# The sums of the second down weights: when GpSimd begins their transfers

### Which function is being tuned?

```python
h = h + concat([o_a, o_b, o_c]) @ w_out                      # end of "mixer 2" (attention)
u = rms_norm(h, ln_ffn) @ w_up                               # the second up products
c = conv_b + sum(conv_w[j] * shifted(u, j) for j in range(3))
gate, val = split(c, 2, axis=-1)
h = h + (silu(gate) * val) @ w_down                          # the second down products
```

### Which lines change?

The twelve transfers of the second block leave mixer 2. GpSimd issues the six of T1 and T3 after the last norm before the second up products, the three of T2 after the first `gate_sums`, and the three of T4 after the second. Their order between groups changes with it: all three groups of one sum follow one another.

```diff
-ADD_AFTER = ((9, 12, 15, 18, 20, 23, 25, 27, 29, 32, 35, 38), (8, 11, 14, 17, 20, 23, 26, 29, 32, 35, 38, 41))
+ADD_AFTER = (9, 12, 15, 18, 20, 23, 25, 27, 29, 32, 35, 38)
...
-                        if normed_units in ADD_AFTER[mx.b]:
-                            sums_added(mx.b, *ADD_ORDER[ADD_AFTER[mx.b].index(normed_units)])
+                        if mx.b == 0 and normed_units in ADD_AFTER:
+                            sums_added(0, *ADD_ORDER[ADD_AFTER.index(normed_units)])
...
+            def sums_of_groups(d, *names):
+
+                for name in names:
+                    for g in range(GROUPS):
+                        sums_added(d, g, name)
...
             norm(3, False)
+            sums_of_groups(1, "T1", "T3")
             gate_sums(0, first=True)
-            with pool.Fori(1, N_MIXED) as q:
+            sums_of_groups(1, "T2")
+            gate_sums(1)
+            sums_of_groups(1, "T4")
+            with pool.Fori(2, N_MIXED) as q:
                 gate_sums(q)
```

### Where does the old version spend its time?

One profiled execution on the slowest core, in us unless ns is written; L12 is line 12 of the kernel. 1 busy time (PEld: TensorE's weight loads), 2 busy tenths in 40 slices (PEclk: granted clock), 3 DMA queues, 4 the chain that ended last, 5 costly groups with the idle time before them and its releaser, 6 DMA issues.

```text
span 1268.7 us, 22131 instructions
## 1 busy us (share of the span) xinstructions
PE 1254.4 (99%) x7684; PEld 1142.8 (90%) x7684; DVE 949.8 (75%) x1732; ACT 729.0 (57%) x1437; POOL 512.3 (40%) x578
## 2 busy tenths in 40 slices
PE   8999999999999999999999999999999999999998
PEld 7999978989999988889999999889889999887887
DVE  6687765799988878884566778457987777789754
ACT  5666744545555556656667778435455555556452
POOL 5576781256655500126788866310121313000000
PEclk9999999999999999999999999999999999999999
DMA  7699732335444467522377953232323333565221
GB/s 232 223 202 235 170 92 100 99 132 202 165 132 165 142 239 217 141 76 76 67 159 139 166 105 89 95 103 90 100 83 93 103 98 99 197 242 166 68 99 67
DMA packets 145607, 173.45 MB, mean 137 GB/s; under 512 B 25420, under 2 KB 111643, under 8 KB 145522
## 3 DMA queue, kind: packets, MB, share of 16 engines
q1 hardware_dynamic: 129600, 145.15, 35.8%
q0 software_dynamic: 15920, 27.18, 12.1%
q10 hardware_dynamic: 2, 0.00, 0.0%
HBM read 170.22 MB, written 39.85 MB: 166 GB/s over the span
## 4 chain that ended last, share of the span: by engine, by line
PE 88%; DVE 6%; POOL 2%; ACT 1%; DMA 1%; issue 1%; ACTq 0%; DVEq 0%; POOLq 0%
PE ps L2844 13%; PE ps L2845 13%; PE ps L2846 13%; PE ps L2963 6%; PE ps L2970 6%; PE ps L2965 6%; PE ps L3096 3%; PE ps L3100 3%; PE ps L3098 3%; PE ps L3140 3%; PE ps L3142 3%; PE ps L3141 3%; PE ps L3058 2%; DVE w_lo L2393 2%; PE ps L3046 1%; PE ps L3047 1%
## 5 line engine op out<-in xcount | busy, mean ns | idle before, releaser
L2844 PE MATMUL ps<-h_hi,w_hi 128*128 128x256 f32 (+1 forms) x748 | 238.3, 319 | 0.0
L2845 PE MATMUL ps<-h_lo,w_hi 128*128 128x256 f32 (+1 forms) x748 | 237.4, 317 | 0.0
L2846 PE MATMUL ps<-h_hi,w_lo 128*128 128x256 f32 (+1 forms) x748 | 237.2, 317 | 0.0
L2963 PE MATMUL ps<-w_hi,h_hi 128*128 128x384 f32 (+2 forms) x512 | 162.6, 328 | 0.0
L2965 PE MATMUL ps<-w_hi,h_lo 128*128 128x384 f32 (+2 forms) x512 | 157.9, 319 | 0.0
L2846 PEld LDWEIGHTS ps<-h_hi,w_lo 128*128 128x128 f32 x748 | 142.6, 191 | 9.6
L2844 PEld LDWEIGHTS ps<-h_hi,w_hi 128*128 128x128 f32 x748 | 142.6, 191 | 9.1 <-DVE h_lo L2140 0.3
L2845 PEld LDWEIGHTS ps<-h_lo,w_hi 128*128 128x128 f32 x748 | 142.7, 191 | 8.5
L1281 POOL TENSOR_TENSOR w_lo<-w_raw,w_hi 128x384 fp32r<-128x384 f32 (+2 forms) x114 | 120.5, 1131 | 26.9 <-ACT w_hi L1524 26.7
L2970 PE MATMUL ps<-w_lo,h_hi 128*128 128x384 f32 (+2 forms) x512 | 101.5, 319 | 0.0
L3140 PE MATMUL ps<-w_hi,st_hi 128*128 128x512 f32 x252 | 98.6, 391 | 0.5 <-DVE st_lo L2404 0.2
(11 more groups left out here) (327 smaller groups left out, 3338.9 us busy)
## 6 DMA issues: line engine op xcount, KB each, us to landing
w_raw<-in_w_up_dram SPq DMA_DIRECT2D x25, 1024.0 KB, 5.3
w_raw<-in_w_in_dram SPq DMA_DIRECT2D x69, 256.0 KB, 4.1
w_raw<-in_w_gate_dram SPq DMA_DIRECT2D x11, 1024.0 KB, 5.3
down_sums<-in_w_down_dram SPq DMA_DIRECT2D x18, 512.0 KB, 5.9
down_sums<-in_w_down_dram SPq DMA_DIRECT2D x36, 256.0 KB, 6.0
down_sums<-in_w_down_dram POOLq DMA_DIRECT2D x12, 768.0 KB, 8.3
down_sums<-down_sums POOLq DMA_DIRECT2D x12, 768.0 KB, 8.7
w_raw<-in_w_out_dram SPq DMA_DIRECT2D x8, 1024.0 KB, 5.1
```

What stands on the lines that cost most here:

```text
L2844: pe.matmul(out_, s_hi, m_hi, start=first and n == 0, stop=False, skip_group_check=True)
L2845: pe.matmul(out_, s_hi, m_lo, start=False, stop=False, skip_group_check=True)
L2846: mm = pe.matmul(out_, s_lo, m_hi, start=False, stop=last and n == len(pairs) - 1, skip_group_check=True)
L2963: pe.matmul(bank, h_hi[:, kb0 + i, tok], hi[:, i, :], start=half == 0 and i == 0, stop=False, skip_group_check=True)
```

### How long did it take before?

| what | value |
|---|---|
| median of three runs | 1268.55 us (1266.91 to 1269.29) |
| the profiled execution's own time | 1270.42 us |
| its span in the trace | 1268.7 us |
| TensorE (PE) busy | 1254.4 us (99%) |
| VectorE (DVE) busy | 949.8 us (75%) |
| ScalarE (ACT) busy | 729.0 us (57%) |
| GpSimd (POOL) busy | 512.3 us (40%) |
| the chain that ended last | PE 88%, DVE 6%, POOL 2%, ACT 1%, DMA 1% |
| transfers of the software queue (q0) | 27.18 MB, 12.1% of 16 engines' span |

### Faster or slower?

The edit hardly moved the run time (+0.40%).

With the change the kernel takes 1273.26 us (median of 8 runs, 1271.57 to 1274.75); beside it the kernel before took 1267.99 us (8 runs, 1266.24 to 1269.99). The ratio is 1.0040, with a 95% interval of 1.0029 to 1.0051: slower by some 5 us. The profiled execution took 1273.45 us, its span is 1271.7 us.

The account below looks back on a forecast made before the run. The prediction took TensorE to bound the kernel at both places, so GpSimd's time counts only where TensorE runs dry behind it. Sum: 1268.55 - 1.25 = 1267.3 us, range 1263.8 to 1270.3 us.

Parts of the forecast that it names:

- The gain in mixer 2: Mixer 2: of twelve issues moved away, 15 us in all, only 1.25 us was forecast to come back.
- that one issue: Mixer 2: the one GpSimd issue found on the chain that ended last, between a prob step and a qk_rs step, 1.25 us.
- the other eleven issues: Mixer 2: GpSimd issues said to pass while TensorE has other work, counted as nothing.
- TensorE's two idle pieces there: Late in mixer 2: 0.61 + 0.58 = 1.2 us of TensorE idle, taken as about the bound for what can come back.
- The issues are free: Second up products: six issues (7.5 us) fit GpSimd's 40.5 us gap, three (3.8 us) its 17 us gap; T4's fall later.
- the DMA engines are only 0.26 busy there: New place, 875 to 960 us: the mean DMA share before the change, given as the reason the transfers fit.
- the transfers have room: New place: the moved transfers fit on the DMA engines, though shared with weight loads that gate sums wait for; no cost added.
- The rival: Up products: T2 and T4 transfers delay loads, TensorE waits some 2 us each, 1271.3 us; slower by over 0.2%: chance 0.14.

### Why was the prediction wrong?

The prediction was 1267.3 us: one issue of 1.25 us taken off the chain in mixer 2, and nothing to pay at the new place. The kernel took 1273.26 us, against 1267.99 us before. Below, a burst is a set of adding transfers issued one right behind the other: the six of T1 and T3 at the head of the second up products, the three of T2 behind the first gate sums, the three of T4 behind the second. A gate sum is GpSimd's sum of loaded up weights for one of the eight mixed pairs, which TensorE multiplies next. "Nearly empty" transfers move 8 of 512 columns.

- **The gain in mixer 2** came as forecast: mixer 2 went from 272.28 to 271.02 us, 1.26 us. Compared matmul by matmul in the two traces, TensorE's lead over the kernel before grows from 0.2 us at 730 us to 1.3 us at 739 us (times of the kernel before), where that one issue had stood on the chain; elsewhere in mixer 2 no more than 0.2 us came back, so the other eleven issues had indeed passed while TensorE had other work. No run put the one issue back alone, and the transfers' traffic left mixer 2 with it. That TensorE's two idle pieces there also made 1.2 us was luck: one of them, 0.61 us, is still there after the change.
- **"The issues are free" on GpSimd** was right: with all twelve issues in the new places, but 8 of 512 columns moved by each, the kernel took 1266.86 us, and TensorE had no wait in the up products.
- **The step that failed** is the one from "the DMA engines are only 0.26 busy there" to "the transfers have room". The prediction said that the transfers share these engines with the loads that the gate sums wait for, but its sum put the delay of these loads at nothing. A share over 85 us says nothing of the moments at which a load must come. The change starts six transfers of 768 KB at once at the head, then three, then three. The DMA share was 0.98 from 862 to 902 us (0.24 before) and 1.09 from 950 to 960 us, where T4's three run. The loads beside them took up to 14.9 us in place of 5.1 (1024 KB) and 11.9 us in place of 3.9 (512 KB).
- **The main cause of the outcome** is the transfers' traffic, begun in bursts: with all twelve nearly empty, 6.4 us of the 1273.26 come back. The largest part is T4's burst, over the second load for the third mixed pair of up weights. That load of 512 KB took 11.9 us where two like it took 3.9 us before; the gate sum, the splitting of weights into high and low parts and TensorE followed it in a row, and TensorE stood still for 3.0 us. With T4's three transfers nearly empty and all others full, the kernel took 1268.19 us, so 5.1 us of the loss hang on them.
- **The other bursts make it worse.** The head's six transfers held one load of up weights, of 1024 KB, to 14.9 us on the chain (5.1 us with all transfers nearly empty) and cost 1.6 us by themselves (1268.48 against 1266.86 us). With the other bursts there, the head's bytes cost 3.8 us (1273.26 against 1269.48 us) and T2's 2.4 us (against 1270.83 us): without the head's the load under T4's burst took 10.4 us and TensorE waited 1.5 us, without T2's 9.4 and 0.7 us. T2 and T4 alone cost 2.6 us; the head and these together cost 6.4 us. VectorE was busy 9.8 of 10 us from 900 to 930 us, which leaves little room to make up a lateness there; no run tested that.
- **Where the extra comes from** was read from traces and not isolated: after the 3.0 us of standing still TensorE's granted clock fell from 1.00 to 0.50, 1.2 GHz in place of 2.4, for about 6 us, which is 3.0 us of work lost. In the profiled execution of the kernel before the clock fell to 0.50 as well, behind a wait of 2.9 us in the first mixer. Where the wait at the third pair was 1.5 us (T2 and T4 alone) or 0.7 us (T2 nearly empty), the clock stayed at 1.00 in the profiled execution. With the change it did not fall in every execution: in six of the eight the mean granted clock was 0.997 or 0.998, in the two others, of 1271.57 and 1272.21 us, it was 1.000. The waits (0.3, 1.0 and 3.0 us) and the clock's 3.0 us make 7.3 of the 7.8 us that the stage got longer in this trace.
- **The rival** named for the other side, 1271.3 us by some 2 us of waiting behind T2's and some 2 us behind T4's transfers, had the mechanism, but not the head's transfers and not the clock, and being slower by over 0.2% got too small a chance, 0.14.

It was not the volume: with the same twelve full transfers in the same stage, four at the head and then one behind each gate sum, the kernel took 1266.64 us, ratio 0.9988 (0.9978 to 0.9997). The order of the transfers between the groups changed there too.

The Trainium skill says, under "Issuing engines are not separate DMA queues" in "DMA: Bandwidth & Descriptors", that DMAs begun by different engines end up on the same 16 DMA engines and interleave there. The trace agrees: GpSimd's transfers and SyncE's loads go by different queues, and the 512 KB load still took 11.9 us instead of 3.9.

### What carries over to other kernels?

Room for a transfer is not read from a mean DMA share, but from the slack of the next load, which is how late it may land before something waits for it: compare that with how long the burst keeps the DMA engines full. If a bulk transfer has no deadline of its own, issue it one piece at a time behind points at which a load has just landed; the same bytes that cost 6.4 us in bursts cost nothing measurable when spread (1266.64 us, against 1266.86 us with nearly empty ones). And a stall of TensorE can cost more than its length: behind the one of 3.0 us the granted clock was 0.50 for about 6 us.

### What was not expected of the hardware?

A load beside three adding transfers took three times as long (11.9 us for 3.9), though of the other queues only GpSimd's moved much data then (2.36 MB from 945 to 970 us). The DMA engines were full (1.08 and 1.09) at 193 and 168 GB/s from 950 to 960 us, while loads alone moved over 380 GB/s near 963 us in the kernel before: beside adding transfers, a low byte rate did not mean free engines. The adding transfers themselves landed later the more of them were queued: 8.5 to 14.9 us from issue for T1 at the head, and 20.0 to 28.6 us for T3 right behind it, against a median of 8.3 us in the kernel before, where they were issued singly.
